# A hybrid SSD and attention encoder layer on 8 cores: decay weights of each pair of heads moved from GpSimd to ScalarE and VectorE

## The chip, the cores and the metric

One Trainium2 chip, 8 NeuronCores in two dies of four (cores 0 to 3 and 4 to 7). All cores run the same program on their own 128 tokens of a sequence of 1024; they don't wait for each other. The metric is device time in microseconds of the slowest core. The engines of a core are TensorE (PE; its weight loads are PEld), VectorE (DVE), ScalarE (ACT), GpSimd (POOL) and SyncE (SP), which issues most DMAs here.

## The reference

One layer, all in float32. What matters here is the bidirectional scan, for each of 32 heads (4 groups of 8 heads, head dimension 64, state 128, chunks of 128 tokens):

```python
proj = rmsnorm(x) @ w_in                       # z, xBC, dt_f, dt_b, q, k, v, gates
xBC = silu(depthwise_conv(xBC, conv_w, conv_b))   # 5 taps; xs, Bm, Cm
dt_f = softplus(dtf_raw + dt_bias_f); dt_b = softplus(dtb_raw + dt_bias_b)
# one direction of the scan, chunk by chunk:
seg = a_cum[l] - a_cum[s]                      # a = dt * A, summed within the chunk
decay_in = exp(where(lower, seg, -inf))
CB = einsum('bclgn,bcsgn->bcgls', Cc, Bc)      # per group
y_diag = einsum('bcgls,bcgrls,bcsgrp->bclgrp', CB, decay_in, x * dt)
y_off = C @ (state of all earlier chunks) * exp(a_cum)
# forward + backward, then
y = y + D_skip[:, None] * xs
y = rmsnorm(y * silu(z)) @ w_ssd_proj
```

Beside it run a windowed attention with 16 heads, an output projection with two gates, and a gated feed-forward layer.

## The kernel before

**Staging.** Each core normalises the tokens, and multiplies by `w_in` in pieces of 128 x 1024 floats (512 KB). Every float32 product is made from three products of split operands: a piece lands in `wraw` (SP's queue, 7 buffers), ScalarE casts it to `whi` (line 523, `hi`), and VectorE (line 897) or GpSimd (line 430, `lo`) subtracts to get the rest `wlo`; a table `LO_BY` says which of the two. TensorE then runs `whi`, `wlo` and `whi` with the low part of the activations.

**The main loop** has 20 steps (`STEPS`), one for each tile of 128 channels: per group g one B tile and four x tiles. In step i TensorE multiplies both halves (`tile_block(i, 0)`, `tile_block(i, 1)`, 24 matmuls of 512 columns each, lines 1301 to 1303), ScalarE moves each half out of PSUM (line 554) and applies the middle tap (565), VectorE adds halos (911, four small operations) and the four other taps (916) to the tile of step i - 1, ScalarE takes silu (570), TensorE turns it (`turn(i - 1)`, line 1409), and VectorE takes the turned tile out with its weights (`turned_out(i - 1)`, 1034 and 1040, for a B tile 1019 and 1027). Between these stand, by hand-written lists `MID` and `END`, the attention (steps 4 to 13) and half z and gate pieces (`zg`, 24 matmuls on lines 1309 to 1312, in END of steps 13 to 19, both halves after step 19's turn of tile 18). The loop is an order for each engine; engines wait for each other by semaphores alone.

**Pairs.** Two x tiles hold 4 heads, a pair q (8 pairs). When the second tile of pair q is turned (steps 3, 5, 8, 10, 13, 15, 18 and after the loop), the pair's weights are prepared; its y is made one step later (steps 4, 6, 9, 11, 14, 16, 19 and late), by `state(q)` (line 1423) and `y_parts(q)` (lines 1437 and 1441), after `tile_block(i, 0)`. The weights of a pair, in `seg`:

- ScalarE issues two DMAs (line 578) that spread the cumulated sums of four heads over 128 partitions, once `y_done` of the pair before frees `seg`.
- GpSimd, at the head of the step, ahead of its rest of a piece: the forward triangle times dt (467, `dt_tri`), then the subtraction of the own sum (458).
- VectorE takes the minimum of both directions (1046, `decay_min`), ScalarE Exp (588).
- GpSimd, at the end of the step, behind all its rests: backward triangle times dt (476), sum (479), times C*B (482), times the decay (486, `w_done`), then D*x (491, `dx_done`).
- TensorE multiplies `seg` with x (1437) and VectorE adds the parts (`y_pair`, 1052 to 1062), the last with `dx`.

After the loop come the attention projection (pieces `attn`), the turns of y, and the late weights in pieces of 1 MB (`lraw`, cast on ScalarE 760, rests on VectorE 1184 and GpSimd 510 in turn).

Of the kernel before, what the change touches and what calls it, by code (L numbers as in the profile page):

```python
# [17 lines left out]
ALU = mybir.AluOpType  # L18
# [137 lines left out]
def build_program():  # L156
# [40 lines left out]
    acum_own = const("acum_own", [P, 2, H])  # L197
# [31 lines left out]
    dt_tri = at("dt_tri", [P, 4, CHUNK], r2 + 16 * K)  # L229
# [3 lines left out]
    cb = at("cb", [P, CHUNK], r2 + 24 * K)  # L233
# [108 lines left out]
    with block:  # L342
# [53 lines left out]
        def _(pool):  # L396
# [57 lines left out]
            def decay_args(q):  # L454

                dt_before(q)
                pool.wait_ge(S("seg_landed"), 32 * (q + 1))
                gp.tensor_tensor(seg[:], seg[:], acum_own[:, :, 4 * q:4 * q + 4].unsqueeze(3).to_broadcast((P, 2, 4, CHUNK)),
                                 ALU.subtract).then_inc(S("seg_done"), 1)

            def dt_before(q):

                if q == 0:
                    pool.wait_ge(S("dt_own_done"), 1)
                else:
                    pool.wait_ge(S("w_done"), q)
                gp.tensor_tensor(dt_tri[:], tri[:, 0, :].unsqueeze(1).to_broadcast((P, 4, CHUNK)), dt_row(0, q), ALU.mult
                                 ).then_inc(S("mask_step"), 1)

            def dt_row(d, q):  # L470
                return dt_own[:, d, 4 * q:4 * q + 4].unsqueeze(2).to_broadcast((P, 4, CHUNK))

            def decay_masks(q):

                pool.wait_ge(S("arg_done"), q + 1)
                gp.tensor_tensor(seg[:, 1], tri[:, 1, :].unsqueeze(1).to_broadcast((P, 4, CHUNK)), dt_row(1, q), ALU.mult
                                 ).then_inc(S("mask_step"), 1)
                pool.wait_ge(S("mask_step"), 4 * q + 2)
                gp.tensor_tensor(seg[:, 1], seg[:, 1], dt_tri[:], ALU.add).then_inc(S("mask_step"), 1)
                pool.wait_ge(S("mask_step"), 4 * q + 3)  # L480
                pool.wait_ge(S("cb_moved"), q // 2 + 1)
                gp.tensor_tensor(seg[:, 1], seg[:, 1], cb[:].unsqueeze(1).to_broadcast((P, 4, CHUNK)), ALU.mult
                                 ).then_inc(S("mask_step"), 1)
                pool.wait_ge(S("mask_step"), 4 * q + 4)
                pool.wait_ge(S("decay_done"), q + 1)
                gp.tensor_tensor(seg[:, 0], seg[:, 0], seg[:, 1], ALU.mult).then_inc(S("w_done"), 1)
                pool.wait_ge(S("x_own_done"), 2 * q + 2)
                if q >= 1:
                    pool.wait_ge(S("y_added"), q)
                xq = y[:, q * 256:(q + 1) * 256].rearrange("p (r e) -> p r e", e=HEAD)  # L490
                gp.tensor_tensor(dx[:].rearrange("p (r e) -> p r e", e=HEAD), xq,
                                 per_head(rows[:, ROW_D + 4 * q:ROW_D + 4 * q + 4], HEAD), ALU.mult).then_inc(S("dx_done"), 1)

            for i in range(STEPS):
                q = pair_prep(i)
                if q is not None:
                    decay_args(q)
                n0 = PIECE["tile", i]
                lo(n0 + LEAD)
                if i == STEPS - 1:  # L500
                    decay_args(PAIRS - 1)
                for n in range(n0 + 1, beside(i).stop if i + 1 < STEPS else NP1):
                    lo(n + LEAD)
                if q is not None:
                    decay_masks(q)
# [1303 lines left out]
```

## Time and profile before

| | us |
|---|---|
| median of 2 runs (lowest, highest) | 703.21 (701.34, 705.09) |
| the profiled execution | 708.56 |
| its span, core 7, from first to last instruction | 707.0 |
| spans of all cores | 689.1 to 707.0 |

Busy, in that span: TensorE 625.7 us (89%), its weight loads 503.1, VectorE 520.0 (74%), ScalarE 344.8 (49%), GpSimd 360.2 (51%).

The profile is one execution, shown for its slowest core. A busy TensorE is not one at its peak: matmuls overlap, and their duration depends on the granted clock. "ps<-y,seg" is an instruction that writes tile ps and reads y and seg; L1437 is its line. An idle time in brackets is put down to what ended it. GpSimd's busy time counts operations from start to end, the time in which they are held up too, and so does VectorE's.

### The profile page before, as it was taken

The numbers are of one execution on the slowest core, as the hardware profiler recorded it, in microseconds if no ns is written. First come the engines' busy times: TensorE is split into PE (matmuls) and PEld (weight loads), VectorE is DVE, ScalarE is ACT, GpSimd is POOL, SyncE is SP. The second block draws the span as 40 slices with busy tenths as digits, with TensorE's granted clock in tenths as the row PEclk, the third lists the DMA queues.
The fourth block names the chain that finished last, engine by engine and source line by source line (L and its number), as shares of the span: only waits on it lengthen the run. The fifth ranks groups of instructions, "written<-read, shape, count | busy, mean of one in ns | idle before, by whom it ended". The sixth has DMA issues, their size and how long they took to land.

```text
span 707.0 us, 8585 instructions; the slowest of 8 cores (689.1 to 707.0 us)
## 1 busy us (share of the span) xinstructions
PE 625.7 (89%) x2786; PEld 503.1 (71%) x2786; DVE 520.0 (74%) x548; ACT 344.8 (49%) x400; POOL 360.2 (51%) x145
## 2 busy tenths in 40 slices
PE   5898986999999999999988999879596779998985
PEld 2696864887887887788876777768475546876763
DVE  3989498763766576565748858977777585799995
ACT  4645443533725454344433445354567446876641
POOL 2445182342421532202726734685598155999992
PEclk9988786888899999999989989999898779999999
DMA  8941180412122111030444454435599765999920
GB/s 233 303 120 56 34 235 2 70 51 30 39 35 46 31 34 58 30 60 31 149 64 145 120 83 129 146 119 116 182 292 339 263 235 239 286 339 341 359 103 30
DMA packets 22155, 98.56 MB, mean 139 GB/s; under 512 B 2464, under 2 KB 2784, under 8 KB 16352
## 3 DMA queue, kind: packets, MB, share of 16 engines
q1 hardware_dynamic: 19728, 93.79, 41.0%
q10 hardware_dynamic: 2384, 4.23, 5.3%
q8 instruction: 23, 0.38, 0.2%
q14 instruction: 20, 0.16, 0.1%
HBM read 97.45 MB, written 0.56 MB: 139 GB/s over the span
## 4 chain that ended last, share of the span: by engine, by line
PE 47%; DVE 16%; issue 13%; POOL 12%; ACT 4%; DMA 3%; POOLq 2%; SPq 2%; DVEq 0%; ACTq 0%
PE ps L1301 9%; PE ps L1302 9%; PE ps L1303 8%; POOL llo L510 5%; DVE cacc L916 5%; POOL wlo L430 3%; DMA wraw<-wp 3%; PE ps L1423 3%; PE ps L1309 2%; PE ps L1310 2%; PE ps L1312 2%; DVE praw L911 2%; PE ps L1409 2%; ACT whi L523 2%; DVE dt_q L974 2%
## 5 line engine op out<-in xcount | busy, mean ns | idle before, releaser
L430 POOL TENSOR_TENSOR wlo<-wraw,whi 128x1024 fp32r<-128x1024 f32 x49 | 132.5, 2720 | 238.5 <-ACT whi L523 230.9
L510 POOL TENSOR_TENSOR llo<-lraw,lhi 128x2048 fp32r<-128x2048 f32 x22 | 128.5, 5869 | 36.9 <-ACT lhi L760 36.9
L1301 PE MATMUL ps<-h_all,whi 128*128 128x512 f32 (+1 forms) x336 | 141.4, 421 | 4.6 <-POOL wlo L430 4.6
L1302 PE MATMUL ps<-h_all,whi 128*128 128x512 f32 (+1 forms) x336 | 137.1, 408 | 0.0
L1303 PE MATMUL ps<-h_all,wlo 128*128 128x512 f32 (+1 forms) x336 | 136.6, 406 | 0.0
L916 DVE SCALAR_TENSOR_TENSOR cacc<-praw,cols_sb,cacc 128x1024 f32<-128x1024 f32 x80 | 129.0, 1612 | 8.9 <-DVE cacc L916 0.5
L1184 DVE TENSOR_TENSOR llo<-lraw,lhi 128x2048 fp32r<-128x2048 f32 x23 | 107.5, 4692 | 12.6 <-ACT lhi L760 12.4
L760 ACT CAST lhi<-lraw 128x2048 fp32r<-128x2048 f32 x45 | 85.3, 1910 | 27.5 <-PE ps L1312 20.3
L523 ACT CAST whi<-wraw 128x1024 fp32r<-128x1024 f32 x76 | 77.7, 1046 | 28.3 <-DMA wraw<-wp 24.3
L554 ACT COPY praw<-ps 128x512 f32<-128x512 f32 x40 | 23.5, 586 | 134.8 <-PE ps L1303 134.8
L1301 PEld LDWEIGHTS ps<-h_all,whi 128*128 128x128 f32 x336 | 68.2, 203 | 23.3 <-issue 10.4
L1303 PEld LDWEIGHTS ps<-h_all,wlo 128*128 128x128 f32 x336 | 67.9, 202 | 14.0
L1302 PEld LDWEIGHTS ps<-h_all,whi 128*128 128x128 f32 x336 | 68.1, 203 | 12.7
L897 DVE TENSOR_TENSOR wlo<-wraw,whi 128x1024 fp32r<-128x1024 f32 x27 | 48.0, 1786 | 20.6 <-ACT whi L523 20.5
L1034 DVE TENSOR_TENSOR xw<-ps,wsel 128x512 f32<-128x512 f32 x32 | 22.0, 686 | 51.1 <-PE ps L1409 51.1
L1309 PE MATMUL ps<-lhi,h_hi 128*128 128x512 f32 (+1 forms) x96 | 36.2, 381 | 3.0 <-POOL llo L510 3.0
L1423 PE MATMUL ps<-xw,b_dir 128*128 128x256 f32 x160 | 36.8, 386 | 0.0
L911 DVE TENSOR_TENSOR praw<-praw,rows_sb 128x14 f32<-128x14 f32 x80 | 36.4, 517 | 0.0
L1310 PE MATMUL ps<-llo,h_hi 128*128 128x512 f32 (+1 forms) x96 | 35.4, 372 | 0.0
L1309 PE MATMUL ps<-whi,h_all 128*128 128x512 f32 x80 | 33.3, 416 | 2.0 <-POOL wlo L430 1.9
L1409 PE MATMUL ps<-ident,cacc 128*128 128x128 f32 x160 | 23.5, 296 | 12.8 <-ACT cacc L570 12.8
L1423 PEld LDWEIGHTS ps<-xw,b_dir 128*128 128x128 f32 x160 | 31.0, 194 | 4.6
(234 smaller groups left out, 1109.6 us busy)
## 6 DMA issues: line engine op xcount, KB each, us to landing
lraw<-wp SPq DMA_DIRECT2D x45, 1024.0 KB, 11.0
wraw<-wp SPq DMA_DIRECT2D x76, 512.0 KB, 5.8
seg<-cum_d ACTq DMA_DIRECT2D x16, 256.0 KB, 7.0
xr<-xt SPq DMA_DIRECT2D x4, 640.0 KB, 13.5
xr<-xt SPq DMA_DIRECT2D x4, 384.0 KB, 7.3
post<-post SPq DMA_DIRECT2D x2, 512.0 KB, 6.6
x_res<-x_own SPq DMA_DIRECT2D x1, 512.0 KB, 8.3
out<-result SPq DMA_DIRECT2D x2, 256.0 KB, 2.1
```

What stands on the lines that cost most here:

```text
L430: gp.tensor_tensor(wlo[n % RAW1][:], wraw[n % RAW1][:], whi[n % RING1][:].bitcast(F32), ALU.subtract).then_inc(S("w_lo_pool"), 1)
L510: gp.tensor_tensor(llo[m % RAW2][:], lraw[m % RAW2][:], lhi[m % RING2][:].bitcast(F32), ALU.subtract).then_inc(S("l_lo_done1"), 1)
L523: sc.copy(whi[n % RING1][:], wraw[n % RAW1][:]).then_inc(S("w_hi_done"), 1)
L760: sc.copy(lhi[m % RING2][:], lraw[m % RAW2][:]).then_inc(S("l_hi_done"), 1)
L911: ve.tensor_tensor(src[:, to, out:out + PAD], src[:, frm, inner], halo(side, to), ALU.mult).then_inc(S("halo_done"), 1)
L916: ins = ve.scalar_tensor_tensor(dst[:], src[:, :, j:j + CHUNK], w(j), dst[:], ALU.mult, ALU.add)
L1184: ve.tensor_tensor(llo[m % RAW2][:], lraw[m % RAW2][:], lhi[m % RING2][:].bitcast(F32), ALU.subtract).then_inc(S("l_lo_done0"), 1)
L1301: te.matmul(dst, wh[:, w], cols_(h_hi, k), start=k == 0, stop=False, skip_group_check=True)
L1302: te.matmul(dst, wh[:, w], cols_(h_lo, k), start=False, stop=False, skip_group_check=True)
L1303: ins = te.matmul(dst, wl[:, w], cols_(h_hi, k), start=False, stop=k == KT - 1, skip_group_check=True)
L1309: te.matmul(dst, a_hi, w_hi[:, c], start=first, stop=False, skip_group_check=True)
L1423: ins = te.matmul(ps[:, 5, d * 256:(d + 1) * 256], b_dir[:, d, j, :], xw[:, j, :], start=first, stop=j == others[-1], skip_group_check=True)
```

## The change

GpSimd keeps only its rests of pieces. What it did for pairs goes as follows.

- **C*B** is taken out of PSUM on VectorE times both triangles, once per group: `cb` has now two planes of 128 columns.
- **The sum's sign.** ScalarE keeps minus the own cumulated sum (`nacum_own`), and subtracts it as the bias of eight Identity operations of 128 columns (`decay_args`), at the head of the preparing step, ahead of its move of block 0.
- **Backward part.** ScalarE writes backward C*B times dt, four copies with a scale (`decay_back`), ahead of Exp.
- **On VectorE**, behind `turned_out` and ahead of the lists and rests that follow (`decay_weights`): D*x, four operations that add forward C*B times dt, and the product with the decay.
- `seg[:, 1]` is not written again, `dt_tri` becomes `dt_cb`. For the last pair, ScalarE's part stands before and VectorE's after its rests of the last zg pieces and the last turned tile.

No DMA is added or moved against its neighbours on its queue, but ScalarE now has its new operations around its two issues. TensorE's program is the same.

```diff
@@ GpSimd @@
-            def decay_args(q):
-                dt_before(q)
-                pool.wait_ge(S("seg_landed"), 32 * (q + 1))
-                gp.tensor_tensor(seg[:], seg[:], acum_own[...], ALU.subtract).then_inc(S("seg_done"), 1)
...
-            def decay_masks(q):
...
-            for i in range(STEPS):
-                q = pair_prep(i)
-                if q is not None:
-                    decay_args(q)
-                n0 = PIECE["tile", i]
-                lo(n0 + LEAD)
...
-                if q is not None:
-                    decay_masks(q)
-            decay_masks(PAIRS - 1)
+            for n in range(PIECE["tile", 0], NP1):
+                lo(n + LEAD)
@@ ScalarE @@
+            def decay_args(q):
+                act.wait_ge(S("seg_landed"), 32 * (q + 1))
+                if q == 0:
+                    act.wait_ge(S("sums_moved"), 4)
+                for d in range(2):
+                    for r in range(QR):
+                        sc.activation(seg[:, d, r, :], seg[:, d, r, :], ACT.Identity, bias=nacum_own[:, d, QR * q + r:QR * q + r + 1]
+                                      ).then_inc(S("seg_done"), 1)
+            def decay_back(q):
+                act.wait_ge(S("cb_moved"), q // 2 + 1)
+                if q:
+                    act.wait_ge(S("w_done"), q)
+                else:
+                    act.wait_ge(S("dt_own_done"), 1)
+                for r in range(QR):
+                    sc.activation(dt_cb[:, r, :], cb[:, 1, :], ACT.Copy, scale=dt_own[:, 1, QR * q + r:QR * q + r + 1]
+                                  ).then_inc(S("back_done"), 1)
...
             for i in range(1, STEPS):
                 q = pair_y(i)
+                if pair_prep(i) is not None:
+                    decay_args(pair_prep(i))
                 tile_move(i, 0)
...
                 if pair_prep(i) is not None:
+                    decay_back(pair_prep(i))
                     decay_exp(pair_prep(i))
@@ VectorE @@
-                    ve.tensor_copy(cb[:], ps[:, 2, 0:CHUNK]).then_inc(S("cb_moved"), 1)
+                    ve.tensor_tensor(cb[:], ps[:, 2, 0:CHUNK].unsqueeze(1).to_broadcast((P, 2, CHUNK)), tri[:], ALU.mult
+                                     ).then_inc(S("cb_moved"), 1)
...
+            def decay_weights(q):
+                if q:
+                    dve.wait_ge(S("y_added"), q)
+                dve.wait_ge(S("x_own_done"), 2 * q + 2)
+                xq = y[:, q * 256:(q + 1) * 256].rearrange("p (r e) -> p r e", e=HEAD)
+                ve.tensor_tensor(dx[:]..., xq, per_head(rows[...], HEAD), ALU.mult).then_inc(S("dx_done"), 1)
+                dve.wait_ge(S("back_done"), QR * (q + 1))
+                for r in range(QR):
+                    ve.scalar_tensor_tensor(dt_cb[:, r, :], cb[:, 0, :], dt_own[:, 0, QR * q + r:QR * q + r + 1], dt_cb[:, r, :],
+                                            ALU.mult, ALU.add).then_inc(S("dt_cb_done"), 1)
+                dve.wait_ge(S("dt_cb_done"), QR * (q + 1))
+                dve.wait_ge(S("decay_done"), q + 1)
+                ve.tensor_tensor(seg[:, 0], seg[:, 0], dt_cb[:], ALU.mult).then_inc(S("w_done"), 1)
...
                 turned_out(i - 1)
+                if pair_prep(i) is not None:
+                    decay_weights(pair_prep(i))
                 fill(END[i])
...
             turned_out(STEPS - 1)
+            decay_weights(PAIRS - 1)
```

## Rows read from the trace of the kernel before

**Rows 1.** Which core is slowest: span and mean granted TensorE clock of the slowest.
```profile
core 7: 707.0 us, clock 0.910
```

**Rows 2.** Who TensorE waited for: total us, times, longest us.
```profile
PE ps L1409 <- ACT cacc L570: 12.8, 4, 6.8
PE ps L1437 <- POOL seg L486: 9.6, 3, 3.3
...
PE ps L1309 <- DVE llo L1184: 8.1, 1, 8.1
...
PE ps L1301 <- POOL wlo L430: 4.6, 3, 2.1
```

**Rows 3.** Stretches: busy us per engine (instructions), granted clock, DMA share, GB/s.
```profile
120.00:200.00 80.00, 80.00 (x331) 65.71 (x330) 52.19 (x90) 38.24 (x50) 27.40 (x18) 0.82 0.23 47
200.00:280.00 80.00, 78.39 (x403) 63.76 (x402) 52.56 (x86) 36.59 (x58) 22.36 (x14) 1.00 0.18 40
```

**Rows 4.** Timeline, TensorE: start, us, instructions, in brackets the idle before and releaser.
```profile
355.98 1.86 PE L1437 MATMUL ps<-y,seg 128*128 128x64 f32 x8 [3.06 <-POOL seg L486]
...
386.80 1.94 PE L1409 MATMUL ps<-ident,cacc 128*128 128x128 f32 x8 [2.91 <-ACT cacc L570]
...
506.71 1.94 PE L1409 MATMUL ps<-ident,cacc 128*128 128x128 f32 x8 [6.78 <-ACT cacc L570]
```

**Rows 5.** Chain of waits, TensorE's pieces: start, us, what.
```profile
296.41 4.32 PE ps L1423 x20
300.72 0.84 PE ps L1437 x8
301.56 1.09 PE ps L1441 x4
...
357.84 1.81 PE ps L1441 x4
...
362.21 0.43 PE ps L1301
...
363.05 0.23 PE ps L1303
```

**Rows 6.** Timeline, GpSimd: the rest of three pieces and of pair 5.
```profile
381.44 2.87 POOL L458 TENSOR_TENSOR seg<-seg,acum_own 128x1024 f32<-128x1024 f32 x1
392.10 8.10 POOL L430 TENSOR_TENSOR wlo<-wraw,whi 128x1024 fp32r<-128x1024 f32 x3 [7.78 <-ACT whi L523]
...
405.82 2.00 POOL L486 TENSOR_TENSOR seg<-seg 128x512 f32<-128x512 f32 x1 [0.20 <-POOL seg L482]
```

**Rows 7.** Timeline, VectorE: the taps alone, then halos and taps beside GpSimd.
```profile
141.90 5.46 DVE L916 SCALAR_TENSOR_TENSOR cacc<-praw,cols_sb,cacc 128x1024 f32<-128x1024 f32 x4
...
395.50 4.79 DVE L911 TENSOR_TENSOR praw<-praw,rows_sb 128x14 f32<-128x14 f32 x4
400.40 8.50 DVE L916 SCALAR_TENSOR_TENSOR cacc<-praw,cols_sb,cacc 128x1024 f32<-128x1024 f32 x4
```

**Rows 8.** Timeline, ScalarE: a silu of 1024 columns; eight scaled copies of 128.
```profile
332.08 1.06 ACT L570 ACTIVATE cacc<-cacc 128x1024 f32<-128x1024 f32 x1
...
516.87 2.17 ACT L764 ACTIVATE y_hi<-ps,cols_sb 128x128 fp32r<-128x128 f32 x8
```

**Rows 9.** VectorE's nearest operations: tile seg, durations min/median/max ns; then timeline.
```profile
L1046 DVE TENSOR_TENSOR seg<-seg x8: 677/684/2877, 147.3 to 505.2; 128x512 f32<-128x512 f32 x8
...
482.39 0.43 DVE L1062 TENSOR_TENSOR y<-dx,yt 128x256 f32<-128x256 f32 x1 [0.17 <-DVE yt L1057]
...
520.43 2.14 DVE L1189 SCALAR_TENSOR_TENSOR y_lo<-ps,cols_sb,y_hi 128x128 fp32r<-128x128 f32 x8
```

**Rows 10.** Who GpSimd waited for.
```profile
POOL seg L458 <- DMA seg<-cum_d: 29.0, 3, 11.8
```

**Rows 11.** The last pair: VectorE's rests of the attention weights, GpSimd's first late rest.
```profile
514.61 5.89 DVE L897 TENSOR_TENSOR wlo<-wraw,whi 128x1024 fp32r<-128x1024 f32 x2 [0.25 <-ACT whi L523]
...
528.13 4.56 POOL L510 TENSOR_TENSOR llo<-lraw,lhi 128x2048 fp32r<-128x2048 f32 x1
```

More of the change, by code:

```diff
@@ L196, in build_program @@
     rows = const("rows_sb", [P, N_ROWS])
-    acum_own = const("acum_own", [P, 2, H])
+    nacum_own = const("nacum_own", [P, 2, H])
     ea = const("ea", [P, 2, H])
@@ L228, in build_program @@
     seg = at("seg", [P, 2, QR, CHUNK], r2 + 12 * K)
-    dt_tri = at("dt_tri", [P, 4, CHUNK], r2 + 16 * K)
+    dt_cb = at("dt_cb", [P, QR, CHUNK], r2 + 16 * K)
     h_sb = at("h_sb", [P, 2, 4 * HEAD], r2 + 18 * K)
@@ L232, in build_program @@
     c_t = at("c_t", [P, G, CHUNK], r2 + 22 * K)
-    cb = at("cb", [P, CHUNK], r2 + 24 * K)
+    cb = at("cb", [P, 2, CHUNK], r2 + 24 * K)
     r3 = room(2 * NT * SEG * 4 + 8 * K)
@@ L453, in _ @@
                 lo(n + LEAD)
-            def decay_args(q):
-                dt_before(q)
-                pool.wait_ge(S("seg_landed"), 32 * (q + 1))
[L458 to L468, printed above, removed]
@@ L470, in dt_row @@
-            def dt_row(d, q):
-                return dt_own[:, d, 4 * q:4 * q + 4].unsqueeze(2).to_broadcast((P, 4, CHUNK))
-            def decay_masks(q):
[L475 to L492, printed above, removed]
@@ L494, in _ @@
-            for i in range(STEPS):
-                q = pair_prep(i)
-                if q is not None:
-                    decay_args(q)
-                n0 = PIECE["tile", i]
-                lo(n0 + LEAD)
[L500 to L503, printed above, removed]
-                if q is not None:
-                    decay_masks(q)
-            decay_masks(PAIRS - 1)
+            for n in range(PIECE["tile", 0], NP1):
+                lo(n + LEAD)
@@ L747, in _ @@
                 hi(PIECE["zg", 3, k] + LEAD)
+                if k == KT // 2:
+                    decay_args(PAIRS - 1)
+                    decay_back(PAIRS - 1)
                 if k == KT // 2 + 1:
@@ L1043, in decay_min @@
             def decay_min(q):
-                dve.wait_ge(S("seg_done"), q + 1)
+                dve.wait_ge(S("seg_done"), 2 * QR * (q + 1))
                 ve.tensor_tensor(seg[:, 0], seg[:, 0], seg[:, 1], ALU.min).then_inc(S("arg_done"), 1)
+            def decay_weights(q):
[3 more added lines that the diff above has]
+                xq = y[:, q * 256:(q + 1) * 256].rearrange("p (r e) -> p r e", e=HEAD)
+                ve.tensor_tensor(dx[:].rearrange("p (r e) -> p r e", e=HEAD), xq,
+                                 per_head(rows[:, ROW_D + 4 * q:ROW_D + 4 * q + 4], HEAD), ALU.mult).then_inc(S("dx_done"), 1)
+                dve.wait_ge(S("back_done"), QR * (q + 1))
[5 more added lines that the diff above has]
+                ve.tensor_tensor(seg[:, 0], seg[:, 0], dt_cb[:], ALU.mult).then_inc(S("w_done"), 1)
             def y_pair(q):
```

3 lines of the change are left out of this document (2 added, 1 removed).

## The prediction

> **What bounds the kernel now.** I read the cores first. They spread from 689.1 to 707.0 us, and the profiled execution is that of core 7, the slowest [rows 1]; its 708.6 us lie 5.4 above the median of the runs shown, 703.2. I forecast a difference on this execution and take it off the median. Then the waits of TensorE, the busiest engine, of which four kinds bear on the change [rows 2]. Three waits on GpSimd's last weight product cost 9.6 us, four on the silu behind VectorE's convolution 12.8, three on GpSimd's rest of a piece 4.6, and one on VectorE's late rest 8.1. The timeline says where: none of the three waits on the weights is in the first four pairs; they are pairs 4, 5 and 6 (steps 14, 16, 19), where the z and gate pieces give GpSimd three rests a step instead of one [rows 4, 6]. Between 120 and 270 us TensorE hardly waits at all [rows 3], so there the change can only hide or hurt.
>
> A wait costs more than its length. After the 3.06 us before pair 4's products, eight of them take 1.86 us and the next four 1.81, against 0.84 and 1.09 for the same work in pair 3; then 512-column matmuls go at 0.43 us each, until at 363.05 they go at 0.23 [rows 4, 5]. Those are TensorE's two clock levels, 1.2 and 2.4 GHz. So this wait brings 1.0 + 0.7 + eight matmuls x 0.2 = 3.3 us on top.
>
> Why is the product late? GpSimd works in program order. For pair 5 it makes three rests (8.10 us from 392.10) and only then four operations of pair 5, the last from 405.82 to 407.82; TensorE goes on at once [rows 6]. Meanwhile VectorE is slow as well: four halo operations take 4.79 us and the four taps 8.50, where the taps alone take 5.46 [rows 7]. The two engines hold each other up, whole operations at a time.
>
> **The change, part by part.** GpSimd loses per pair: the two products with triangles, their sum, the C*B product, the decay product, D*x and the subtraction of the cumulated sum. At 2.0 us each beside VectorE (2.87 for the subtraction) [rows 6], seven operations are at most 6 x 2.0 + 2.87 = 14.9 us a pair in the late steps. Nothing of the rests moves; they start as before, when ScalarE has cast.
>
> ScalarE gets, per pair, eight Identity operations of 128 columns with a bias and four scaled copies. The nearest row has eight scaled copies of 128 columns in 2.17 us, 0.27 each [rows 8]: 2.2 + 1.1 = 3.3 us a pair, 26 in all. The eight stand ahead of the move of block 0 of the step, behind which the cast of a piece, the silu and then the step's second move are queued, and TensorE waits for those. They wait for the two DMAs of seg; GpSimd waited 29.0 us in three goes for these [rows 10]. That wait comes to ScalarE, but ScalarE would there wait anyway for TensorE's block 0: between the products of a pair (which let the DMAs go) and the next block 0 lie two blocks of 24 matmuls and a half of pieces with 24 more, 3 x 24 x 0.23 = 16.6 us at full clock [rows 5], and the longest GpSimd waited in one go was 11.8 [rows 10]. If that cover went, each late us would be one of the step. I take 0; upper end 1 us a pair for the odd pairs, 4 us. The four copies stand behind the silu and delay Exp and the second move by 1.1 us; the weights aren't due before the next step, and the move has as much slack as TensorE's block is longer. I take 0, upper end 1.1 in each of the four late steps.
>
> VectorE gets, per pair, D*x (256 columns, 0.43), four operations of 128 columns (1.1, from eight in 2.14) and the decay product (512 columns, 0.68) [rows 9]: 2.2 us, 18 in all; lower end that, upper end with GpSimd's rests in the way. The mask of C*B goes from 128 to 256 columns, four times, 0.1 us each: nothing. These operations sit behind the move of the turned tile and ahead of the next halos and taps. Their own due time is easy: after the turn TensorE has 24 + 24 matmuls and the state product, 5.5 + 5.5 + 4.3 = 15.3 us [rows 5], before it wants the weights. So the three waits on weights go. What is late next is the convolution. From turn to silu VectorE and ScalarE need 1.6 (two moves of 512 columns and a small one) + 1.4 (rest) + 0.4 (halos) + 5.5 (taps) + 1.1 (silu) [rows 7, 8, 9] = 10.0 us, 12.2 with the new 2.2. GpSimd's three rests, 8.1 us [rows 6], can hold VectorE for no longer than they last: 20.3 at most. TensorE has between these turns 3 x 5.5 + 4.3 + 1.9 = 22.7 us in a step with a pair's products, so it fits with 2.4 to spare. In a step without them it has 16.5 and VectorE up to 18.1 (no new work there): a wait of up to 1.6 can stay.
>
> The blocking is the point at which a page speaks against the change. Four halo operations of 14 or fewer columns took 4.79 us beside GpSimd [rows 7]. The Trainium skill, SBUF — State Buffer, section SBUF: two separate sides, says that VectorE operations with two SBUF inputs and GpSimd's operations take a shared port pair as an exclusive lock, whole instructions long; the trace agrees. By that rule all six moved operations have become ones that must take the lock, and with three rests to meet the 2.2 us become up to 10.3.
>
> The last pair is different: its VectorE work stands between the last move and the rests of attention pieces 5 and 7, which TensorE uses within 3 us; those two took 5.89 us from 514.61 [rows 11]. New work of 2.2 us, 4 at worst, goes in front of them: I take 3 lost, with a little half clock. GpSimd in turn is free to start its first late rest, now at 528.13 [rows 11], when the cast is there, some 3 us earlier, and TensorE waits for what comes of it: 3 back. Together 0, from -4 to +4.
>
> **The sum**, on core 7: waits on weights 9.6; their half clock, 3.3 for the one shown, about 8 for the three; of the 12.8 on the silu the 6.78 before the last turn stays (four rests in a row stand in it, no work of a pair), and of the other 6.0 the 2.91 at 386.80, where GpSimd's subtraction of 2.87 from 381.44 stands inside the taps [rows 4, 6], and half of the rest: 4.5, with 1.5 of half clock; of the 4.6 on rests, 2, since GpSimd is not behind a pair's work. 9.6 + 8 + 4.5 + 1.5 + 2 = 25.6. Off go 1.6 for the tight step without products. Gain 24: 684.6 on this execution, 679 against the median.
>
> **The rivals.**
> *The convolution takes the wait's place.* If the spare 2.4 us is not there (the rests come later in the step, and the cast before them waits on DMA), each of the three vanished waits comes back in front of a turn at about 2 us with as much half clock: 24 - 3 x 4 = 12 gained, 691. Against it: VectorE also loses GpSimd's 14.9 us a pair as an opponent.
> *The clock.* Core 7 had 0.82 granted in 120 to 200 us with 331 matmuls at TensorE fully busy, and 1.00 in the next 80 with 403 [rows 3]. If fewer gaps brought that clock to 340 to 510 us, some 140 us of work would stretch by what lies between the two, (403 - 331) / 403 = 18%, 25 us; I price two thirds of it, 17: 696. Against it: 200 to 280 us has hardly any gap and full clock.
> *The end falls otherwise.* The 8.1 us wait [rows 2] stands behind VectorE's output sum of pair 7, which runs beside GpSimd's late rests of over 4.5 us each [rows 11]. If the new order misses the collision on the slow cores, 8 more: 671.
> *Slower.* VectorE's six operations each wait for a GpSimd operation of 2.7 us: 6 x 2.7 + 2.2 = 18.4 a pair. That is 16 past the 2.4 spare, in three late steps 48, less the 24: 727. It decides from about 10 us a pair on, for then 3 x (10 - 2.4) eats the 24 (with half clock earlier). Against it: there are three rests a step, not six.
>
> **How the numbers follow.** A 2% difference is about what can be told from none. Forecast 0.65 (own range 672 to 688), convolution 0.14, clock 0.06, end 0.08, slower 0.07. Faster by over 2% means below 689.1: forecast without its tail 0.63, end 0.08, a piece of the convolution case 0.02: 0.73. Within 2%: 0.20. Slower: 0.07. The range goes from the end case with a little more, 668, to the clock case, 696.
>
> **What would show it.** After the change no wait of ps on seg at the product; GpSimd some 85 us less busy; VectorE's halos and taps shorter in 340 to 490 us, with its busy time about equal; ScalarE 26 us more; full clock in 350 to 370 and 400 to 420 us; the 6.8 us before the last turn still there. Wrong if waits on the silu rise above their 12.8 us, if ScalarE's moves come late behind the seg DMAs, or if the granted clock falls without a gap.

## The result, and the profile after

| | us | against before on the same chip |
|---|---|---|
| before, median of 10 | 701.89 | |
| after, median of 11 | 685.8 | 0.9718 [0.9679, 0.9758] |
| after again, beside the first experiments (`e0_change`) | 679.81 | 0.9709 [0.9688, 0.973] |
| after again, beside the last ones (`e0_again`) | 683.47 | 0.976 [0.9719, 0.9801] |
| forecast | 679.0 (668 to 696) | 0.966 |

Faster by 2.8%: 19.8 us of 701.9, where 24 were forecast. Medians move by some us from chip to chip, and some launches are disturbed (up to 728.75 us); the ratios leave those out.

The profiled execution took 678.99 us. Its slowest core is core 1. The page's busy times:

```profile
PE 604.4 (89%) x2786; PEld 485.5 (72%) x2786; DVE 523.7 (77%) x596; ACT 372.2 (55%) x496; POOL 272.9 (40%) x89
```

ScalarE does 27.4 us more than before, GpSimd 87.3 less, and VectorE 3.7 more. VectorE's new operations take 25.8 us in eight pairs (13.3 for the sums, 7.5 for the products, 5.0 for D*x), where 18 was their time undisturbed. Against that its taps fell from 129.0 us to 116.3, its halos from 41.1 to 36.8 and its rests of pieces from 48.0 to 44.2. Who TensorE waited for (core 1; total, times, longest), which answers to [rows 2]:

```profile
PE ps L1407 <- ACT cacc L520: 10.5, 5, 6.8
...
PE ps L1307 <- DVE llo L1182: 8.1, 1, 8.1
PE ps L1299 <- POOL wlo L430: 6.9, 4, 1.9
PE ps L1307 <- POOL llo L460: 6.2, 10, 0.9
...
PE ps L1307 <- DVE wlo L875: 3.6, 1, 3.6
```

No wait on the weights is left. The silu wait fell a little, the wait on VectorE's late rest stands, and two waits are larger than before or new: on GpSimd's rests of a piece, and on VectorE's rest of an attention piece. Where they are (TensorE's timeline; start, us, and in brackets the idle before):

```profile
368.77 1.06 PE L1407 MATMUL ps<-ident,cacc 128*128 128x128 f32 x8 [0.89 <-ACT cacc L520]
...
377.21 0.47 PE L1299 MATMUL ps<-h_all,whi 128*128 128x512 f32 x1 [1.89 <-POOL wlo L430]
...
478.31 1.94 PE L1407 MATMUL ps<-ident,cacc 128*128 128x128 f32 x8 [6.80 <-ACT cacc L520]
...
493.32 0.47 PE L1307 MATMUL ps<-whi,o_hi 128*128 128x512 f32 x1 [3.62 <-DVE wlo L875]
...
524.86 0.77 PE L1307 MATMUL ps<-lhi,y_hi 128*128 128x512 f32 x1 [8.09 <-DVE llo L1182]
```

The turn that had waited 2.91 us [rows 4] now waits 0.89 and takes 1.06 us, not 1.94: full clock. The 6.8 us before the last turn are unchanged. VectorE's timeline of pair 4 in step 13, of step 15, and of the last pair:

```profile
329.86 3.28 DVE L1037 SCALAR_TENSOR_TENSOR dt_cb<-cb,dt_own,dt_cb 128x128 f32<-128x128 f32 x4
333.32 2.63 DVE L1041 TENSOR_TENSOR seg<-seg,dt_cb 128x512 f32<-128x512 f32 x1 [0.17 <-DVE dt_cb L1037]
...
371.35 0.41 DVE L1033 TENSOR_TENSOR dx<-y,rows_sb 128x256 f32<-128x256 f32 x1
371.68 1.13 DVE L1037 SCALAR_TENSOR_TENSOR dt_cb<-cb,dt_own,dt_cb 128x128 f32<-128x128 f32 x4
372.98 0.69 DVE L1041 TENSOR_TENSOR seg<-seg,dt_cb 128x512 f32<-128x512 f32 x1 [0.17 <-DVE dt_cb L1037]
...
377.96 4.75 DVE L889 TENSOR_TENSOR praw<-praw,rows_sb 128x14 f32<-128x14 f32 x4
382.82 5.45 DVE L894 SCALAR_TENSOR_TENSOR cacc<-praw,cols_sb,cacc 128x1024 f32<-128x1024 f32 x4
...
485.86 2.14 DVE L1033 TENSOR_TENSOR dx<-y,rows_sb 128x256 f32<-128x256 f32 x1
487.92 3.25 DVE L1037 SCALAR_TENSOR_TENSOR dt_cb<-cb,dt_own,dt_cb 128x128 f32<-128x128 f32 x4
491.35 0.69 DVE L1041 TENSOR_TENSOR seg<-seg,dt_cb 128x512 f32<-128x512 f32 x1 [0.17 <-DVE dt_cb L1037]
491.95 2.35 DVE L875 TENSOR_TENSOR wlo<-wraw,whi 128x1024 fp32r<-128x1024 f32 x2
...
512.25 4.47 DVE L1051 TENSOR_TENSOR yt<-yt 128x256 f32<-128x256 f32 x1
...
517.42 4.49 DVE L1057 TENSOR_TENSOR y<-dx,yt 128x256 f32<-128x256 f32 x1 [0.17 <-DVE yt L1052]
```

And GpSimd's beside them:

```profile
374.60 8.02 POOL L430 TENSOR_TENSOR wlo<-wraw,whi 128x1024 fp32r<-128x1024 f32 x3 [11.09 <-ACT whi L473]
...
485.30 4.93 POOL L430 TENSOR_TENSOR wlo<-wraw,whi 128x1024 fp32r<-128x1024 f32 x2 [1.85 <-ACT whi L473]
...
507.26 9.17 POOL L460 TENSOR_TENSOR llo<-lraw,lhi 128x2048 fp32r<-128x2048 f32 x2 [4.26 <-ACT lhi L738]
517.14 4.49 POOL L460 TENSOR_TENSOR llo<-lraw,lhi 128x2048 fp32r<-128x2048 f32 x1 [0.70 <-ACT lhi L738]
```

In step 15 the moved operations end at 373.67, before GpSimd's three rests start at 374.60: they cost 2.2 us, undisturbed. Only the halos meet the rests (4.75, as 4.79 in [rows 7]), and the taps behind them take 5.45 where they took 8.50. In step 18 they take as little. In step 13 the sums and the product meet three rests that start at 330.43, and D*x to product takes 6.4 us (329.53 to 335.95), on all eight cores alike; TensorE waits for nothing there. In the last pair the same work meets two rests and takes 6.2 us (485.86 to 492.04), and the output sum of pair 7 meets the late rests: 4.47 and 4.49 us for operations of 0.42.

**Equal cores compared.** The difference of the two profiled executions, 29.6 us, flatters the change. In 120 to 200 us before, cores 0, 1, 6 and 7 had a granted clock of 0.82, as core 7 in [rows 3], and the others 0.98 to 1.00; after, all eight have 1.00. Core 7's row of this stretch, after:

```profile
120.00:200.00 80.00, 78.58 (x381) 63.90 (x380) 61.93 (x99) 44.93 (x75) 13.46 (x5) 1.00 0.25 52
```

With 331 matmuls before and 381 here in 80 us, (381 - 331)/381 x 80 = 10.5 us of core 7's 32.5 are that stretch, and 22 are left. That is a rough count, since the two kernels don't have the same matmuls there. By TensorE's turns, from the first to the ninth, core 7 takes 143.0 us before and 135.3 after, 7.7 less, and cores 2 to 5 take 137.0 and 135.2, 1.8 less: some 6 us for the stretch, and 26 to 27 left. Cores 2 to 5 have no such stretch. For them, from the timelines, the span, the start of the last turn, and from there to the last of TensorE's turns of `merged` (the page's L1671, L1673 before):

| core | span before, after | last turn before, after | from there to last merged turn |
|---|---|---|---|
| 2 | 695.1, 671.8 (-23.3) | 496.75, 473.94 | 68.9, 68.8 |
| 3 | 691.0, 676.8 (-14.2) | 496.58, 477.05 | 63.9, 69.5 |
| 4 | 689.1, 674.3 (-14.8) | 495.05, 474.89 | 63.6, 69.0 |
| 5 | 698.0, 674.2 (-23.8) | 497.46, 474.79 | 69.1, 68.7 |

Up to the last turn all four gain, 21.3 us on the mean. The stretch behind it came in two lengths before, 63.6 to 63.9 (also cores 0 and 6) and 68.9 to 69.1 (also 1 and 7), and comes in the longer one alone after: 68.7 to 69.6 on all eight. What makes the short one, core 3 of before, TensorE and then VectorE and GpSimd:

```profile
524.76 0.77 PE L1309 MATMUL ps<-lhi,y_hi 128*128 128x512 f32 x1 [4.85 <-POOL llo L510]
...
538.05 0.47 PE L1309 MATMUL ps<-lhi,y_hi 128*128 128x512 f32 x1 [0.46 <-DVE llo L1184]
```
```profile
533.10 0.87 DVE L1056 TENSOR_TENSOR yt<-yt 128x256 f32<-128x256 f32 x1
...
534.67 0.43 DVE L1062 TENSOR_TENSOR y<-dx,yt 128x256 f32<-128x256 f32 x1 [0.17 <-DVE yt L1057]
```
```profile
520.09 13.60 POOL L510 TENSOR_TENSOR llo<-lraw,lhi 128x2048 fp32r<-128x2048 f32 x3
```

There GpSimd's late rests came late enough to run three in a row until 533.69, and the output sum fell in the gap behind them. After the change they start earlier, 19.0 us behind the last turn on core 1 (497.28 - 478.31) where it was 23.5 on core 3 (520.09 - 496.58), and on all eight cores the sum falls among them.

### The profile page after: what moved, and what is told of

It is laid out like the page before. It is cut to its first block, busy times and chain, and to the rows that moved or that the text cites. A ratio compares the mean times of both kernels' runs of the same rounds, so it can differ in the third digit from the quotient of the medians.

```text
span 677.4 us, 8658 instructions; the slowest of 8 cores (670.6 to 677.4 us)
## 1 busy us (share of the span) xinstructions
PE 604.4 (89%) x2786; PEld 485.5 (72%) x2786; DVE 523.7 (77%) x596; ACT 372.2 (55%) x496; POOL 272.9 (40%) x89
## 4 chain that ended last, share of the span: by engine, by line
PE 47%; DVE 20%; issue 13%; ACT 6%; POOL 6%; DMA 4%; POOLq 2%; SPq 2%; DVEq 0%; ACTq 0%
PE ps L1299 8%; PE ps L1300 8%; PE ps L1301 8%; DVE cacc L894 5%; POOL llo L460 5%; PE ps L1421 4%; PE ps L1307 3%; PE ps L1308 3%; PE ps L1310 3%; DVE praw L889 3%; DVE dt_q L952 2%; DMA wraw<-wp 2%; ACT whi L473 2%; PE ps L1407 2%; POOLq L342 2%
## 5 line engine op out<-in xcount | busy, mean ns | idle before, releaser
L430 POOL TENSOR_TENSOR wlo<-wraw,whi 128x1024 fp32r<-128x1024 f32 x49 | 130.0, 2667 | 335.5 <-ACT whi L473 335.4
L1299 PE MATMUL ps<-h_all,whi 128*128 128x512 f32 (+1 forms) x336 | 136.4, 406 | 6.9 <-POOL wlo L430 6.9
L1300 PE MATMUL ps<-h_all,whi 128*128 128x512 f32 (+1 forms) x336 | 133.0, 396 | 0.0
L1301 PE MATMUL ps<-h_all,wlo 128*128 128x512 f32 (+1 forms) x336 | 132.6, 395 | 0.0
L894 DVE SCALAR_TENSOR_TENSOR cacc<-praw,cols_sb,cacc 128x1024 f32<-128x1024 f32 x80 | 116.3, 1454 | 9.2 <-DVE cacc L894 0.5
L1299 PEld LDWEIGHTS ps<-h_all,whi 128*128 128x128 f32 x336 | 64.7, 193 | 25.0 <-issue 12.9
L1301 PEld LDWEIGHTS ps<-h_all,wlo 128*128 128x128 f32 x336 | 65.0, 193 | 13.4
L1300 PEld LDWEIGHTS ps<-h_all,whi 128*128 128x128 f32 x336 | 65.0, 194 | 12.2
L504 ACT COPY praw<-ps 128x512 f32<-128x512 f32 x40 | 23.3, 582 | 89.4 <-PE ps L1301 89.4
L875 DVE TENSOR_TENSOR wlo<-wraw,whi 128x1024 fp32r<-128x1024 f32 x27 | 44.2, 1647 | 16.8 <-ACT whi L473 16.7
L889 DVE TENSOR_TENSOR praw<-praw,rows_sb 128x14 f32<-128x14 f32 x80 | 32.2, 462 | 0.0
L1308 PE MATMUL ps<-wlo,h_all 128*128 128x512 f32 x80 | 31.2, 390 | 0.0
```

The lines of the kernel that those rows point to most:

```text
L430: gp.tensor_tensor(wlo[n % RAW1][:], wraw[n % RAW1][:], whi[n % RING1][:].bitcast(F32), ALU.subtract).then_inc(S("w_lo_pool"), 1)
L894: ins = ve.scalar_tensor_tensor(dst[:], src[:, :, j:j + CHUNK], w(j), dst[:], ALU.mult, ALU.add)
L1299: te.matmul(dst, wh[:, w], cols_(h_hi, k), start=k == 0, stop=False, skip_group_check=True)
L1300: te.matmul(dst, wh[:, w], cols_(h_lo, k), start=False, stop=False, skip_group_check=True)
L1301: ins = te.matmul(dst, wl[:, w], cols_(h_hi, k), start=False, stop=k == KT - 1, skip_group_check=True)
L1308: te.matmul(dst, a_hi, w_lo[:, c], start=False, stop=False, skip_group_check=True)
```

## The experiments

Line numbers in rows are those of each kernel. The loop's turns are called by the step in which they stand.

**1. The change once more**, to have its time beside the parts below.

> The changed kernel itself, beside the others on one chip. If my reading of the two traces holds, it takes 0.972 of the time before (some 682 of 702 us). Cores whose TensorE had the full clock in 120 to 200 us before (2 to 5) went from a mean span of 693.3 to 674.8 us, so about 18.5 us are the change's own; the other theory, that a good part of the difference is the clock of the two cores that had 0.82 there, gives 0.985 or more here.

0.9709 [0.9688, 0.973], 20.4 us of 699.95. Its spans say how the slowest core stands to the others. The three launches of after that the ratio counts give 24 spans between 669.4 and 678.5, mean 674.2, mean of the slowest core 677.9. The six of before give 48 spans in two clumps: 25 below 693, mean 689.3, and 23 above, mean 697.2; slowest core 698.6 on the mean. So a core of the upper clump gains 23.0 us, one of the lower 15.1, and the slowest core 20.7.

**2. The tail alone**: the change, but with the subtraction on GpSimd, one operation at the head of the step.

```diff
+            def decay_args(q):                       # GpSimd, ahead of lo(n0 + LEAD)
+                pool.wait_ge(S("seg_landed"), 32 * (q + 1))
+                gp.tensor_tensor(seg[:], seg[:], nacum_own[...], ALU.add).then_inc(S("seg_done"), 1)
...
-                dve.wait_ge(S("seg_done"), 2 * QR * (q + 1))
+                dve.wait_ge(S("seg_done"), q + 1)
```

> The change without its head: the subtraction of the cumulated sum stays one GpSimd operation of 1024 columns at the head of the step, the rest of the change is made. My theory puts 9.6 (waits on the weights) + 8 (their half clock) + 2 on this part and 4.5 + 1.5 on the head: a gain of 12 to 15 us (ratio 0.980), with the wait of 2 to 3 us before the turn in step 15 back. The rival, that it is GpSimd's removed operations beside VectorE's taps as a whole that count, gives this part no more than 8 us.

0.9774 [0.9747, 0.9801]: 15.8 us gained. No wait on the weights, but two turns wait again:

```profile
373.97 1.14 PE L1418 MATMUL ps<-ident,cacc 128*128 128x128 f32 x8 [2.59 <-ACT cacc L534]
...
437.60 1.07 PE L1418 MATMUL ps<-ident,cacc 128*128 128x128 f32 x8 [1.99 <-ACT cacc L534]
```

**3. The head alone**: before, with only the subtraction on ScalarE.

```diff
-                gp.tensor_tensor(seg[:], seg[:], acum_own[...], ALU.subtract).then_inc(S("seg_done"), 1)
...
+                        sc.activation(seg[:, d, r, :], seg[:, d, r, :], ACT.Identity, bias=acum_own[...]
+                                      ).then_inc(S("seg_done"), 1)
```

> The kernel before, with only the subtraction moved to ScalarE's eight Identity operations. My theory: the three waits on GpSimd's product stay (9.6 us), the wait before the turn in step 15 goes, gain 3 to 6 us (ratio 0.993). The rival, that the wait for the seg DMAs at the head of ScalarE's step costs time, gives 1.00 or slower.

0.993 [0.991, 0.995]: 4.9 us gained. The wait before the turn in step 15, which was expected to go, stays at 2.10 where [rows 4] have 2.91; the three waits on the product stay, 9.6 us:

```profile
342.52 1.94 PE L1448 MATMUL ps<-y,seg 128*128 128x64 f32 x8 [3.08 <-POOL seg L483]
```

15.8 + 4.9 = 20.7 against 20.4 for the whole: the two parts add up, and the tail is three quarters. All waits for silu together, on the mean of the eight cores, are 14.3 us before, 12.2 here, 13.8 with the tail alone and 10.0 with both.

**4. The clock by itself, too long a filler**: before, with 12 filler matmuls of plain float32 ahead of TensorE's wait on the product for pairs 4, 5 and 6.

```diff
+                if q in (4, 5, 6):
+                    keep_warm(2, 12)
                 pe.wait_ge(S("w_done"), q + 1)
```

> The kernel before, with 12 filler matmuls of 512 columns (no part of the result) on TensorE ahead of each of the three late waits for the weights. They take 12 x 0.23 = 2.8 us of waits of 3.1 to 3.3 us, so nothing is later for them. If the half clock behind a wait is a cost of its own (I put 8 us on the three), the time falls by 5 to 8 us (ratio 0.990) while GpSimd's product is as late as before. If it is only how matmuls look in the trace, or if what follows waits for VectorE anyway, 1.00.

1.0218 [1.02, 1.0235], slower by 15 us. I had mis-sized the filler: it outlasts the wait that it was to fill.

```profile
347.01 10.46 PE L1341 MATMUL ps<-ones 128*128 128x512 f32 x24
357.31 1.00 PE L1439 MATMUL ps<-y,seg 128*128 128x64 f32 x8
358.14 1.08 PE L1443 MATMUL ps<-h_sb,c_t 128*128 128x256 f32 x4
```

But the products take 1.00 us and the next four 1.08, against 1.86 and 1.81 behind the wait [rows 4, 5]. As a time it decides nothing; the next run repeats it at the right length.

**5. The same with 3 fillers** (`keep_warm(2, 3)`).

> As e3_warm, but with 3 fillers in each of the three waits: a filler of plain float32 took 10.46 / 12 = 0.87 us there, not 0.23, so 12 of them outlasted the wait by 7 us and more. Three take 2.6 us. If the half clock is a cost of its own: 3 to 8 us less than before (ratio 0.990 to 0.995), with the product still waited for by about 0.5 us. If not: 1.00.

0.9932 [0.9896, 0.9967]: 4.8 us gained, by the interval 2.3 to 7.3, with the weights as late as before.

```profile
344.86 2.74 PE L1341 MATMUL ps<-ones 128*128 128x512 f32 x6
348.10 1.08 PE L1439 MATMUL ps<-y,seg 128*128 128x64 f32 x8 [0.51 <-POOL seg L486]
```

The product is there 348.10 - 344.86 = 3.2 us after the fillers begin, as long as the wait was. So the half clock behind a wait is a cost of its own, and that is all this kernel takes away. Of the 8 us forecast for the three waits, 5 come back here; the turn in step 15 gives some away, it waits 3.35 us in place of 2.91, since TensorE is there sooner and VectorE is not.

**6. The last pair behind the attention rests**: the change, with `decay_weights(PAIRS - 1)` after VectorE's rests of pieces 5 and 7.

```diff
-            decay_weights(PAIRS - 1)
             for n in range(PIECE["attn", 0], NP1):
                 lo(n + LEAD)
+            decay_weights(PAIRS - 1)
```

> The change, with VectorE's work for the last pair behind its rests of attention pieces 5 and 7 instead of ahead of them. The wait of 3.6 us on VectorE's rest goes. If nothing else takes its place the time falls by 3.6 us and up to 2 of half clock (against the change 0.993 to 0.995, against before 0.965). The rival: the weights of pair 7 or the low part of y come later by the same 2 to 6 us and TensorE waits there, 0 gained.

0.9674 [0.9646, 0.9701], where 0.965 was expected. The 3.6 us wait on the rest is gone. On the slowest core the wait on late rests is 5.84 + 2.16 = 8.0, and from the last turn to the last merged turn it still takes 68.5 us; on the eight cores that stretch takes 62.4 to 68.5. So the 3.6 us come through on some cores and are eaten by the next wait on others. The interval reaches that of the change; on its own the edit isn't settled.

**7. The back copies at the head of the step**: the change, with `decay_back` right behind `decay_args`, so that ScalarE's casts come sooner after the turn.

```diff
                     decay_args(pair_prep(i))
+                    decay_back(pair_prep(i))
...
-                    decay_back(pair_prep(i))
                     decay_exp(pair_prep(i))
```

> The change, with ScalarE's four backward copies at the head of the step behind the eight Identity operations, where ScalarE waits for TensorE anyway, instead of ahead of Exp. In the changed kernel the four casts of step 15 begin at 373.4 us, and TensorE waits 1.9 us for GpSimd's rest of a piece at 377.2 (and again in step 18, 1.9). With the casts 1.2 us earlier these two waits fall to some 0.7 each: 2 to 3 us gained (against before 0.968). If it is not the copies that make the casts late: no difference to the change.

0.9735 [0.9705, 0.9765]: nothing gained. TensorE's and ScalarE's timeline in step 15:

```profile
372.07 1.06 PE L1407 MATMUL ps<-ident,cacc 128*128 128x128 f32 x8 [0.62 <-ACT cacc L520]
380.30 0.47 PE L1299 MATMUL ps<-h_all,whi 128*128 128x512 f32 x1 [1.68 <-POOL wlo L430]
```
```profile
376.50 3.87 ACT L473 CAST whi<-wraw 128x1024 fp32r<-128x1024 f32 x4
```

The casts start 4.43 us behind the turn, in the change 4.65 (373.42 behind 368.77): 1.3 us of copies gone gain 0.2, because ScalarE now waits for VectorE's minimum ahead of Exp (4.4 us in four goes, where the change has 0.6 in one). The wait falls by the same 0.2, from 1.89 to 1.68. It hangs on the casts, as I had thought, but the copies don't set them.

**8. The output sum behind a late rest**: the change, with VectorE's rest 4 ahead of `y_pair(PAIRS - 1)`.

```diff
+            late_lo(4)
             y_pair(PAIRS - 1)
-            for m in (4, 6):
-                late_lo(m)
+            late_lo(6)
```

> The change, with VectorE's late rest 4 ahead of the output sum of pair 7 instead of behind it. In the changed kernel the sum is held up twice, 4.5 us each, by GpSimd's late rests, and all eight cores wait 7.5 to 8.2 us for the rest behind it. If that order is the cause: the wait falls below 3 us, 5 to 8 us gained (against before 0.960 to 0.964). The rival: the turn of y's last quarter, which needs the sum, becomes what TensorE waits for, and the 8 us only change their name.

0.968 [0.9642, 0.9717], where 0.960 to 0.964 was expected; the interval reaches that of the change. The 8 us wait is gone; TensorE then waits 2.4 to 5.1 us, 4.9 on most cores, for the output sum itself, the half that the rival had. From the last turn to the last merged turn: 64.3 to 65.5 us on the eight cores, where the change has 68.7 to 69.6. So it takes 4 to 5 us out of that stretch. But it doesn't take the collision away. VectorE on core 5:

```profile
512.04 3.99 DVE L1051 TENSOR_TENSOR yt<-yt 128x256 f32<-128x256 f32 x1
...
516.72 3.96 DVE L1057 TENSOR_TENSOR y<-dx,yt 128x256 f32<-128x256 f32 x1 [0.17 <-DVE yt L1052]
```

The sum is held up twice by 4 us, on every core. What the experiment shows is the price of the order: a rest that TensorE wants stands behind a sum that is held up. What the collision itself costs was not measured.

**9. The change once more**, beside the last three.

> The changed kernel once more, as the yardstick of this chip for the three others: 0.971 of before, as on the other two occasions (0.9718, 0.9709).

0.976 [0.9719, 0.9801]. On the slowest core, 4, the waits are those of the profile above (3.51 on the attention rest, 7.56 on the late rest). The stretch behind the last turn takes 68.6 to 69.0 us on cores 0, 1, 4 and 5, and 71.4 to 72.1 on the others, where one held-up operation of the sum takes 3.2 us and the wait on the late rest is 6.1. These four have a lower granted clock there, 0.71 to 0.75 in 520 to 560 us against 0.78 to 0.89.

**10. Experiments 6 and 8 together.**

> The change with both late repairs: the last pair's weights behind the attention rests, and late rest 4 ahead of the output sum of pair 7. Alone they gave 0.9674 and 0.968 against 0.971. If the two waits are separate, the gains add: 0.963 to 0.965. The rival: each wait removed turns up behind the other (in e6 TensorE waited 4.9 us for the sum of pair 7 instead of 7.5 to 8.2 for the rest): 0.967.

0.967 [0.9638, 0.9702], against 0.976 of the change on this chip. Against before it is the figure that the rival gave, and no lower than either edit had alone (0.9674 and 0.968 beside other launches): that the two gains add is not shown. The stretch behind the last turn takes 61.0 to 65.0 us. What is left in it:

```profile
478.20 1.94 PE L1407 MATMUL ps<-ident,cacc 128*128 128x128 f32 x8 [6.79 <-ACT cacc L520]
...
523.91 1.09 PE L1622 MATMUL ps<-ident,y 128*128 128x128 f32 x4 [5.48 <-DVE y L1062]
```

**11. And a rest of GpSimd held back**: experiment 10, with GpSimd's rest of attention piece 0 waiting for the last taps.

```diff
             def lo(n):
+                if n == PIECE["attn", 0]:
+                    pool.wait_ge(S("conv_done"), STEPS)
```

> As e7_two, and GpSimd makes its rest of attention piece 0 only once VectorE has finished the last tile's taps. Before and after the change the last turn waits 6.8 us, with VectorE's halos and taps at 4.8 + 9.3 us beside four of GpSimd's rests in a row, where alone they take 0.4 + 5.5. If those rests are the cause, one out of four gives back 2 to 2.5 us and the wait falls to some 4.5 (0.960 to 0.962). If the wait comes from elsewhere: 6.8 and the time of e7_two.

0.9632 [0.9592, 0.9672], the lowest ratio of all: (1 - 0.9632) x 702 = 26 us under before, and its interval lies under that of the change on the same chip. It overlaps that of experiment 10, so what holding the rest back gives by itself is not settled by the time. TensorE's last turn, and VectorE's halos and taps ahead of it:

```profile
473.65 1.94 PE L1409 MATMUL ps<-ident,cacc 128*128 128x128 f32 x8 [5.20 <-ACT cacc L522]
```
```profile
459.62 7.08 DVE L891 TENSOR_TENSOR praw<-praw,rows_sb 128x14 f32<-128x14 f32 x4
466.80 5.45 DVE L896 SCALAR_TENSOR_TENSOR cacc<-praw,cols_sb,cacc 128x1024 f32<-128x1024 f32 x4
```

In the change the same halos take 4.83 us and the taps 9.32. Both together fall from 14.15 to 12.53, and the wait from 6.79 to 5.20: 1.6 us each, where 2 to 2.5 were expected. The other cores wait 3.5 to 5.2.

**12. VectorE's new work more than doubled**: the change, with five more D*x, each waited for, some 3 us a pair. They write what the sixth writes again.

```diff
+                for _ in range(5):
+                    link(ve.tensor_tensor(dx[:]..., xq, per_head(rows[...], HEAD), ALU.mult))
                 ve.tensor_tensor(dx[:]..., xq, per_head(rows[...], HEAD), ALU.mult).then_inc(S("dx_done"), 1)
```

> The change, with VectorE's D*x made six times over for every pair (the same values): five more operations of 256 columns, each waited for, some 0.55 us each with the wait, 2.7 us more a pair, so that the new work on VectorE is doubled. I put 2.4 us of spare time on a step with a pair's products: in the three late pairs before the last the extra cost is then 0.3 us each and in the last pair all 2.7, the attention steps hide theirs: 2 to 5 us slower than the change (0.974 to 0.978). The rival, that VectorE's program sets the pace of every step since the change, gives 8 x 2.7 = 22 us: no faster than before.

0.9948 [0.9898, 0.9998], against 0.976 [0.9719, 0.9801]: 13 us slower than the change, where 2 to 5 were expected and 22 by the rival. Where it goes, on the mean of the eight cores against `e0_again`: the last turn starts at 482.0 us in place of 474.0, and the stretch behind it takes 75.0 us in place of 70.2.

The 8.0 us ahead of the last turn are not lost in the late steps. From turn to turn it takes 27.0, 23.1 and 23.2 us where pairs 1, 2 and 3 are prepared (steps 5, 8 and 10), in place of 23.3, 20.4 and 20.6: 8.9 more in the three. From the eleventh turn to the last it takes 177.2 us, in place of 178.0. Steps 5, 8 and 10 hold attention: behind the added work VectorE's attention operations come later, and TensorE waits for them, and for the copy of the state that ScalarE makes (1.7 us each in steps 8 and 10), with half clock behind. On core 2:

```profile
197.83 0.88 PE L1527 MATMUL ps<-k_t,q_t 64*128 64x384 f32 x2 [1.48 <-DVE o_sb L1097]
```

The same three steps take as long in the change as before it on cores 2 to 5 (23.3, 20.4, 20.6), so the 2.2 us of the change itself are hidden there, and 3 more are not. Behind the last turn, the attention projection waits 6.1 to 10.4 us for VectorE's rest, 9.84 on core 2, instead of 3.0 to 3.8. VectorE in step 15 and in the last pair:

```profile
375.31 2.53 DVE L1034 TENSOR_TENSOR dx<-y,rows_sb 128x256 f32<-128x256 f32 x5
...
378.29 7.59 DVE L1040 SCALAR_TENSOR_TENSOR dt_cb<-cb,dt_own,dt_cb 128x128 f32<-128x128 f32 x4
...
387.79 0.39 DVE L889 TENSOR_TENSOR praw<-praw,rows_sb 128x14 f32<-128x14 f32 x4
388.28 5.45 DVE L894 SCALAR_TENSOR_TENSOR cacc<-praw,cols_sb,cacc 128x1024 f32<-128x1024 f32 x4
...
487.39 6.25 DVE L1034 TENSOR_TENSOR dx<-y,rows_sb 128x256 f32<-128x256 f32 x5
```

In step 15 the four masked sums now meet GpSimd's rests and take 7.59 us instead of 1.13. But then the halos don't, and take 0.39 instead of 4.75. From the first D*x to the end of the taps: 375.31 to 393.73, 18.4 us, against 371.35 to 388.27, 16.9 in the change. In these two traces the three rests hold VectorE up once, whatever stands in their way. In the last pair 3 us of added work make TensorE's wait on the attention rest some 3 to 7 us longer.

## Why the prediction was right or wrong

The result lies in the range and on the side that held most of the chance. The sum was 24, the ratio gives about 20. I take the steps in their order, with the waits of TensorE on cores 2 and 5: they had full clock in 120 to 200 us before, and core 7's order at the end, on which the sum was made. The numbers are means over the two, change minus before; the last column is the mean over all eight cores of the same two profiles.

| term | forecast | cores 2 and 5 | all eight |
|---|---|---|---|
| waits on weights | -9.6 | -10.1 | -9.7 |
| silu (4.5 off, 1.6 stays) | -2.9 | -5.2 | -4.3 |
| GpSimd's rests of pieces | -2 | +0.2 | +2.4 |
| the end: attention rest, late rests | 0 | +3.5 - 3.1 = +0.4 | +3.5 - 0.3 = +3.2 |
| half clock and all else | -9.5 | -8.9 | -15.0, with the slow stretch of four of them |
| span | -24 | -23.6 | -23.4 |

On cores 2 and 5 the errors on silu and on the rests, 2.3 and 2.2, cancel. That the sum comes out there is in part luck.

**Weights: right.** The waits are gone, and experiments 2 and 3 show that it is the tail that takes them away: 15.8 us with it, 4.9 with the subtraction alone, which was forecast to shorten only the turn's wait.

**Half clock: right in kind, its size not shown.** Experiment 5 gains 4.8 us (2.3 to 7.3) with the weights as late as ever, where I had put 8 on the three waits. I had taken the price of the three from the one in [rows 5]. The table's 8.9 is what is left when the waits are taken off the span; it was not measured by itself.

**Silu: under-sized by 2.3, by 1.4 on all eight.** On cores 2 and 5 some 0.7 of it is the last turn, which waits 5.4 on core 2 after and 6.8 before. I let GpSimd's rests hold VectorE in full and left 2.4 us to spare in a step with products. In steps 15 and 18 the moved operations fall into the gap between the turn and the cast that lets the rests start. In step 13 they don't, and take 6.4 us without a wait of TensorE, and experiment 12 shows for step 15 that even when they don't, the rests hold VectorE up once and not once an operation. There VectorE spent 11.4 us on the weights (375.31 to 386.74), more than the 10 from which I let the slower case decide, and still TensorE waited neither for the weights nor before the next turn. In the attention steps 5, 8 and 10 there is less to spare: the same 3 us more cost 2.5 to 3.7 each.

**Rests of pieces: missed, by 2.2 on cores 2 and 5 and by 4.4 on all eight.** I took 2 us off, since GpSimd would no longer be behind a pair's work. The sum of these waits, those of the z and gate pieces with them, didn't fall: two of 1.9 us stand in steps 15 and 18 of the profile after. In step 15 of core 7 before, TensorE began the next block 394.78 - 386.80 = 7.98 us behind the turn, at half clock, and the casts came 390.92 - 386.80 = 4.12 behind it: no wait. After, it could begin 377.21 - 1.89 - 368.77 = 6.55 behind, 1.4 sooner, and the casts come 4.65 behind, 0.5 later. 1.4 + 0.5 is the wait of 1.9. So most of it is full clock handed on to the next engine in line, and the rest is ScalarE's later casts. The copies alone don't explain these 0.5 us: experiment 7 takes them out of the way and gives 0.2 back, since Exp then waits for VectorE's minimum. So my step "four copies: 0" is wrong by 0.2 to 0.5; the upper end of 1.1 held.

**The end: right on the cores of core 7's kind, wrong on the others.** Both halves of "3 lost, 3 back" came: a new wait of 3.3 to 3.9 us on the attention rest on every core, and on cores 1, 2, 5 and 7 the waits on GpSimd's late rests down from 8.9 to 6.1. What I didn't see is that half the cores ended in another order, in which the output sum of pair 7 missed the late rests; those had a stretch of 63.8 us and have 69 now, and of the cores at full clock these, 3 and 4, gained 14 to 15 us in place of 23 to 24. On all eight the end cost 3.2 us where I had put 0. I had the collision as a rival with the other sign (the new order misses it, 671); the change brought it to all cores instead. Experiment 8 takes 4 to 5 us out of that stretch by putting a rest ahead of the sum; the sum is still held up in it.

**From a core to the slowest core: a step that was missing.** The prediction says: "I forecast a difference on this execution and take it off the median." One core's difference isn't that of the slowest of eight. The cores agreed with the sum, 23.3, 23.8 and, in the launches beside experiment 1, 23.0 on the mean of the upper clump. But the slowest core fell by 20.7 there, because it stands 1.4 above its clump before (698.6 to 697.2) and 3.7 above the mean of all after (677.9 to 674.2). Once every core is of one kind, the slowest is the worst of eight in their spread of 9 us. That term was not in the sum, and is 3.7 - 1.4 = 2.3 of the some 4 us that are missing. The rest is within the intervals, and was not taken apart.

**The rivals.** The convolution didn't take the wait's place (silu waits fell: the three turns of the late steps that waited 2.91, 0.89 and 2.25 on core 7 wait 0.89, 0.94 and 0.44 on core 1 after). The clock didn't fall without a gap: 0.98 in 340 to 420 us. The slower case has its mechanism, but bounded: in the last pair the moved work takes 6.2 us in place of 2.2 and costs the 3.6 us wait, in pair 4 it takes 6.4 and costs nothing; in the loop, six blocked operations in a row can't be, since there are three rests. That rival's price of 18.4 us a pair can't be reached in this order. The rule of the Trainium skill, SBUF — State Buffer, section SBUF: two separate sides, that the two engines lock a shared port pair against each other for whole instructions, agrees with the rows: 0.39 us for four halos alone and 4.75 beside rests, 1.13 and 7.59 for the four sums.

**The seg DMAs** hold ScalarE's head back once, for pair 3 in step 10, 0.5 to 3.5 us by the core; that is one of the odd pairs for which I had 1 us as the upper end. It cost TensorE nothing: the step takes 20.6 us from turn to turn, as before. In the other pairs the eight operations start without such a wait. They take 2.44 us, where 2.2 was forecast.

```profile
264.20 2.45 ACT L543 ACTIVATE seg<-seg,nacum_own 128x128 f32<-128x128 f32 x8 [3.46 <-DMA seg<-cum_d]
...
360.86 2.44 ACT L543 ACTIVATE seg<-seg,nacum_own 128x128 f32<-128x128 f32 x8
```

**Open**: why cores 0, 1, 6 and 7 had a granted clock of 0.82 in 120 to 200 us before and none after; what experiment 6 is worth alone; and what the collision of the last output sum with the late rests costs by itself.

## What to carry over

- Two engines that lock each other out pay for the shorter one's presence once: count how long the partner's operations last in that stretch, not how many of one's own meet them. Work put in the gap before the partner is released costs its bare time. Look for the spare time step by step: the same 3 us were free in the late steps here and cost 2.5 to 3.7 in the attention steps.
- A wait of TensorE of some 3 us costs more than its length, through half clock behind it: 3.3 us more by one trace, 1.6 on the mean of three waits by experiment 5. When it goes, the next engine in line must be able to follow: look at what stands right behind the wait at full clock.
- The last turn of a loop has other neighbours than the turns in it, and cores can pass it in different orders. Read the end on every core, and forecast the slowest of them, not one of them.

## What the runs showed of the hardware

A filler matmul of 512 columns in plain float32 is two instructions, 10.46 / 12 = 0.87 us at full clock, nearly four times the 0.23 us pitch of the split matmuls beside it [rows 5]. I had sized experiment 4 by the latter.

Four halo operations of 14 and fewer columns took 7.08 us beside three rests of 7.2, and four sums of 128 columns 7.59: in these rows what an operation costs beside a longer partner goes by the partner's length and not by its own size.
